# Expert loop of a mixture-of-experts encoder step: order of the work on three engines, weights split in three parts instead of two

**Profile.** How to read it: one execution, slowest core, us unless ns; L and a number is a source line. 1 busy time by engine, 2 the same in 40 slices (tenths; PEclk the granted TensorE clock), 3 DMA queues, 4 the chain that set the end, 5 groups by cost and what they waited for, 6 DMA issues and landing times.

```text
span 1420.8 us, 22301 instructions
## 1 busy us (share of the span) xinstructions
PE 1264.7 (89%) x8549; PEld 1130.7 (80%) x8549; DVE 796.2 (56%) x938; ACT 616.8 (43%) x819; POOL 67.5 (5%) x132
## 2 busy tenths in 40 slices
PE   5989999999999999999989989982788888888880
PEld 4989999999999999999989989982455555555550
DVE  4437374473755736547365444326567677677645
ACT  5434243343433434335343222232566666666632
POOL 0001010010100101001010000003000000000002
PEclk9999999999999999999999999965799999999995
DMA  5261121211121112121102235533888888888836
GB/s 186 95 208 54 58 71 61 72 47 61 65 67 56 61 61 65 53 71 61 63 22 80 80 103 164 211 136 127 293 319 322 321 323 325 316 329 328 313 126 220
DMA packets 49434, 212.80 MB, mean 150 GB/s; under 512 B 5920, under 2 KB 8496, under 8 KB 37104
## 3 DMA queue, kind: packets, MB, share of 16 engines
q1 hardware_dynamic: 41200, 194.05, 39.2%
q0 software_dynamic: 2928, 10.05, 2.1%
q10 hardware_dynamic: 5264, 8.13, 1.6%
HBM read 181.25 MB, written 30.96 MB: 149 GB/s over the span
## 4 chain that ended last, share of the span: by engine, by line
PE 78%; DVE 7%; ACT 6%; DMA 4%; issue 3%; POOL 1%; SPq 0%; ACTq 0%; DVEq 0%; POOLq 0%
PE proj L620 25%; PE proj L1337 15%; PE wideB L1358 6%; PE proj L987 5%; PE wideA L378 4%; PE proj L930 3%; PE wideB L370 3%; PE wideB L384 2%; PE wideA L1324 2%; DVE xbl L1426 2%; ACT xbh L1422 2%; PE small L987 2%; DMA wraw<-in_w_in 1%; PE small L1178 1%; POOL scr_rows L1783 1%
## 5 line engine op out<-in xcount | busy, mean ns | idle before, releaser
L620 PE MATMUL proj<-xnh,whi 128*128 128x288 f32 x1152 | 347.9, 302 | 11.1 <-DVE xnl L1868 6.3
L620 PE MATMUL proj<-xnl,whi 128*128 128x288 f32 x1152 | 347.2, 301 | 0.0
L620 PE MATMUL proj<-xnh,wlo 128*128 128x288 f32 x1152 | 347.0, 301 | 0.0
L620 PEld LDWEIGHTS proj<-xnh,whi 128*128 128x128 f32 x1152 | 217.9, 189 | 12.3 <-issue 5.7
L1414 DVE TENSOR_TENSOR elo<-eraw,ehi 128x4096 fp32r<-128x4096 f32 x64 | 214.6, 3354 | 19.8 <-ACT ehi L1404 19.8
L620 PEld LDWEIGHTS proj<-xnl,whi 128*128 128x128 f32 x1152 | 217.8, 189 | 0.0
L620 PEld LDWEIGHTS proj<-xnh,wlo 128*128 128x128 f32 x1152 | 217.8, 189 | 0.0
L1337 PE MATMUL proj<-ehi,xbh 128*80 128x512 f32 x256 | 111.0, 433 | 33.9 <-DVE xbl L1426 33.9
L632 DVE TENSOR_TENSOR wlo<-wraw,whi 128x1024 fp32r<-128x1024 f32 x72 | 95.1, 1321 | 58.1 <-ACT whi L628 57.1
L1404 ACT ACTIVATE ehi<-eraw 128x4096 fp32r<-128x4096 f32 x32 | 116.1, 3627 | 0.5
L1337 PE MATMUL proj<-elo,xbh 128*80 128x512 f32 x256 | 109.9, 429 | 0.0
(11 more groups left out here) (329 smaller groups left out, 2370.2 us busy)
## 6 DMA issues: line engine op xcount, KB each, us to landing
wraw<-in_w_in SPq DMA_DIRECT2D x72, 512.0 KB, 3.3
eraw<-in_w_gate SPq DMA_DIRECT2D x32, 1024.0 KB, 4.9
eraw<-in_w_up SPq DMA_DIRECT2D x32, 1024.0 KB, 7.2
eraw<-in_w_down SPq DMA_DIRECT2D x32, 1024.0 KB, 5.5
wraw<-in_w_out SPq DMA_DIRECT2D x24, 512.0 KB, 3.7
xb<-scr_rows SPq DMA_DIRECT2D x32, 320.0 KB, 6.0
scr_y<-yout SPq DMA_DIRECT2D x32, 320.0 KB, 5.7
scr_gate<-gate ACTq DMA_DIRECT2D x16, 288.0 KB, 2.1
```

Of the source, the lines that this page charges most:

```text
L620: mm = pe.matmul(out, w[:, kc, :], x[:, kc, hh * HALF:(hh + 1) * HALF], start=(j == 0), stop=(j == 23))
```

**Starting point.**

| | us |
|---|---|
| Median of 3 runs | 1423.37 (1412.16 to 1427.58) |
| Profiled execution | span 1420.8 |
| TensorE busy in the span | 1264.7 (89%) |
| VectorE, ScalarE busy in the span | 796.2 (56%), 616.8 (43%) |
| Expert loop, about 1000 to 1370: 1200 to 1250, TensorE / VectorE / ScalarE busy of 50.00 | 43.92 / 33.88 / 32.89 |
| The same stretch: granted TensorE clock, DMA share, GB/s | 0.93, 0.88, 320 |
| Ten experts by the chain of work, from one start of `xbh` (1200.80) to the tenth after it (1319.27) | 118.47, so 11.85 each |
| One `hid` product on VectorE (L1485), two hidden transposes on TensorE (L1346) | 0.42, 0.46 |
| One silu (L1432), one `hth` (L1436), one `htl` (L1490), one `yout` (L1444) | 0.38, 0.30, 0.32, 1.02 |

**Reference program.**

```python
# hier_moe, after the routing: t is 576 x 1024, 32 experts, hidden width 256
def step(acc, xs):
    wg, wu, wd, c = xs
    hdn = jax.nn.silu(t @ wg) * (t @ wu)
    return acc + c[:, None] * (hdn @ wd), None
```

**Modification.** The weights are split in three parts of 2048 columns (gate, up, down), each with its own arrival and its own step on ScalarE and VectorE. On TensorE the hidden transposes and the down product of b-1 and the row transposes of b+1 all stand inside the gate/up matmuls of b. The orders on ScalarE, VectorE and in the queue of loads are new as well.

```diff
+        PARTS = 3
+        def part_cols(part):
+            return slice(GU // 2 * part, GU // 2 * (part + 1)) if part < 2 else slice(GU, 24 * DE)
...
-        def gate_up(pe, b, k, between=None):
-            pe.wait_ge(e_low, 2 * b + 1)
-            pe.wait_ge(e_xl, b + 1)
-            wait(pe, e_hid, b - 1)
-            for j in range(3 * KC):
+        def gate_up(pe, b, k, j0, j1):
+            if j0 == 0:
+                pe.wait_ge(e_low, PARTS * b + 2)
+                pe.wait_ge(e_xl, b + 1)
+                wait(pe, e_hid, b - 1)
+            for j in range(j0, j1):
...
         def expert_tensor(pe, b, k, first=False, last=False):
-            if last:
+            gate_up(pe, b, k, 0, 6)
+            if not first:
+                hidden_turned(pe, b - 1, 1 - k)
+            gate_up(pe, b, k, 6, 15)
+            if not first:
                 down(pe, b - 1, 1 - k)
-            gate_up(pe, b, k, None if first or last else lambda: down(pe, b - 1, 1 - k))
+            gate_up(pe, b, k, 15, 21)
             if not last:
                 rows_turned(pe, b + 1, 1 - k)
-            hidden_turned(pe, b, k)
+            gate_up(pe, b, k, 21, 24)
...
         def expert_scalar(act, b, k, first=False, last=False):
+            if not first:
+                silu_gate(act, b - 1, 1 - k)
             if not last:
                 weights_high(act, b + 1, 1 - k, 0)
             if not first:
+                hidden_high(act, b - 1, 1 - k)
+            if not last:
+                weights_high(act, b + 1, 1 - k, 1)
+            if not first:
                 y_copy(act, b - 1, 1 - k)
             if not last:
-                weights_high(act, b + 1, 1 - k, 1)
-            silu_gate(act, b, k)
-            if not last:
                 rows_high(act, b + 1, 1 - k)
-            hidden_high(act, b, k)
+                weights_high(act, b + 1, 1 - k, 2)
...
-        def expert_vector(dve, b, k, last=False):
+        def expert_vector(dve, b, k, first=False, last=False):
+            if not first:
+                hidden_set(dve, b - 1, 1 - k)
             if not last:
                 weights_low(dve, b + 1, 1 - k, 0)
-            hidden_set(dve, b, k)
+            if not first:
+                hidden_low(dve, b - 1, 1 - k)
             if not last:
+                weights_low(dve, b + 1, 1 - k, 1)
                 rows_low(dve, b + 1, 1 - k)
-                weights_low(dve, b + 1, 1 - k, 1)
-            hidden_low(dve, b, k)
+                weights_low(dve, b + 1, 1 - k, 2)
...
-            def next_load(b, k):
-                sp.wait_ge(e_low, 2 * (b - 2) + 1)
-                gate_up_load(b, k, e_w[k])
+            def next_load(b, k, stored=None):
+                for half in range(2):
+                    sp.wait_ge(e_low, PARTS * (b - 2) + 1 + half)
+                    half_load(b, k, half, e_w[half][k])
                 sp.wait_ge(e_xt, b - 1)
                 rows_load(b, k)
-                sp.wait_ge(e_low, 2 * (b - 1))
+                if stored is not None:
+                    y_store(stored, k)
+                sp.wait_ge(e_low, PARTS * (b - 1))
                 down_load(b, k, e_wd[k])
```

More of the change, by code:

```diff
@@ L772, in encoder_layer @@
         spread_rows = sem("spread_rows")
-        e_w, e_wd = [sem("e_w0"), sem("e_w1")], [sem("e_wd0"), sem("e_wd1")]
+        e_w = [[sem("e_gate0"), sem("e_gate1")], [sem("e_up0"), sem("e_up1")]]
+        e_wd = [sem("e_wd0"), sem("e_wd1")]
         e_x = [sem("e_x0"), sem("e_x1")]
@@ L1157, in phase3_scalar @@
                     act.activation(tT[c % 2][:, :], wide(c)[:, :], ACT.Copy).then_inc(nx["copied"], 1)
-            for part in range(2):
+            for part in range(PARTS):
                 weights_high(act, 0, 0, part)
@@ L1269, in phase3_vector @@
             link(dve.tensor_copy(table[0:1, TB_FIRST:TB_FIRST + E], ex[0:1, 2, :]))
-            weights_low(dve, 0, 0, 0)
-            weights_low(dve, 0, 0, 1)
+            for part in range(PARTS):
+                weights_low(dve, 0, 0, part)
             link(dve.tensor_scalar(ex[:, 1, :], total, float(BR), None, ALU.is_gt))
@@ L1312, in phase3_vector @@
             assert chain[0] == ROUTE_STEPS, chain
-        DOWN_AT = 12
         GU = 16 * DE
+        PARTS = 3
+        def part_cols(part):
+            return slice(GU // 2 * part, GU // 2 * (part + 1)) if part < 2 else slice(GU, 24 * DE)
         def rows_turned(pe, b, k, arrived=None):
@@ L1325, in rows_turned @@
             mm.then_inc(e_xt, 1)
-        def gate_up(pe, b, k, between=None):
-            pe.wait_ge(e_low, 2 * b + 1)
-            pe.wait_ge(e_xl, b + 1)
-            wait(pe, e_hid, b - 1)
-            for j in range(3 * KC):
+        def gate_up(pe, b, k, j0, j1):
[4 more added lines that the diff above has]
+            for j in range(j0, j1):
                 c, term = divmod(j, 3)
-                if between and j == DOWN_AT:
-                    between()
                 x = (xbh, xbl, xbh)[term][k][:, c, :]
@@ L1338, in gate_up @@
                                stop=(j == 3 * KC - 1))
-            mm.then_inc(e_gu, 1)
+            if j1 == 3 * KC:
+                mm.then_inc(e_gu, 1)
         def hidden_turned(pe, b, k):
@@ L1350, in down @@
             pe.wait_ge(e_hl, b + 1)
-            pe.wait_ge(e_low, 2 * b + 2)
+            pe.wait_ge(e_low, PARTS * b + PARTS)
             wait(pe, e_y, b)
@@ L1388, in phase4_tensor @@
             expert_tensor(pe, EXPERTS - 1, 1, last=True)
+            hidden_turned(pe, EXPERTS - 1, 1)
             down(pe, EXPERTS - 1, 1)
@@ L1393, in further @@
                 rows_turned(pe, b, 0, arrived=(o_x, 16 * j + 16))
-                gate_up(pe, b, 0)
+                gate_up(pe, b, 0, 0, 24)
                 hidden_turned(pe, b, 0)
@@ L1400, in weights_high @@
         def weights_high(act, b, k, part, arrived=None):
-            if part == 0:
-                act.wait_ge(*(arrived or (e_w[k], 16 * (b - k) + 32)))
+            cols = part_cols(part)
+            if arrived:
+                act.wait_ge(*arrived)
+            elif part < 2:
+                act.wait_ge(e_w[part][k], 8 * (b - k) + 16)
+            else:
+                act.wait_ge(e_wd[k], 8 * (b - k) + 16)
+            if part < 2:
                 wait(act, e_gu, b - 1)
-                act.activation(ehi[k][:, 0:GU], eraw[k][:, 0:GU], ACT.Copy).then_inc(e_high, 1)
             else:
-                if not arrived:
-                    act.wait_ge(e_wd[k], 8 * (b - k) + 16)
                 wait(act, e_dn, b - 1)
-                act.activation(ehi[k][:, GU:], eraw[k][:, GU:], ACT.Copy).then_inc(e_high, 1)
+            act.activation(ehi[k][:, cols], eraw[k][:, cols], ACT.Copy).then_inc(e_high, 1)
         def weights_low(dve, b, k, part):
-            dve.wait_ge(e_high, 2 * b + 1 + part)
-            cols = slice(0, GU) if part == 0 else slice(GU, 24 * DE)
+            cols = part_cols(part)
+            dve.wait_ge(e_high, PARTS * b + 1 + part)
             dve.tensor_tensor(elo[k][:, cols], eraw[k][:, cols], ehi[k][:, cols].bitcast(F32), ALU.subtract)\
@@ L1467, in phase4_scalar @@
             expert_scalar(act, EXPERTS - 1, 1, last=True)
+            silu_gate(act, EXPERTS - 1, 1)
+            hidden_high(act, EXPERTS - 1, 1)
             y_copy(act, EXPERTS - 1, 1)
@@ L1472, in further @@
                 b = j + EXPERTS
-                weights_high(act, b, 0, 0, arrived=(o_w, 48 * j + 48))
-                weights_high(act, b, 0, 1, arrived=(o_w, 48 * j + 48))
+                for part in range(PARTS):
+                    weights_high(act, b, 0, part, arrived=(o_w, 48 * j + 48))
                 rows_high(act, b, 0)
@@ L1491, in hidden_low @@
                .then_inc(e_hl, 1)
-        def expert_vector(dve, b, k, last=False):
+        def expert_vector(dve, b, k, first=False, last=False):
+            if not first:
+                hidden_set(dve, b - 1, 1 - k)
             if not last:
                 weights_low(dve, b + 1, 1 - k, 0)
-            hidden_set(dve, b, k)
+            if not first:
+                hidden_low(dve, b - 1, 1 - k)
             if not last:
+                weights_low(dve, b + 1, 1 - k, 1)
                 rows_low(dve, b + 1, 1 - k)
-                weights_low(dve, b + 1, 1 - k, 1)
-            hidden_low(dve, b, k)
+                weights_low(dve, b + 1, 1 - k, 2)
         def phase4_vector(dve):
             rows_low(dve, 0, 0)
-            expert_vector(dve, 0, 0)
-            expert_vector(dve, 1, 1)
-            with dve.Fori(1, EXPERTS // 2 - 1) as i:
+            expert_vector(dve, 0, 0, first=True)
+            for b in range(1, 4):
+                expert_vector(dve, b, b % 2)
+            with dve.Fori(2, EXPERTS // 2 - 1) as i:
                 for k in range(2):
@@ L1510, in phase4_vector @@
             expert_vector(dve, EXPERTS - 1, 1, last=True)
+            hidden_set(dve, EXPERTS - 1, 1)
+            hidden_low(dve, EXPERTS - 1, 1)
             def further(j):
```

(22 more changed lines are left out.)

**Forecast.** The bound was a cycle through TensorE, ScalarE and VectorE program orders: 13.0 us per expert, likeliest 13.5 with the lower clock, against 11.85 before. +1.65 x 31 = 51 us gave 1472 us, range 1445 to 1502.

**Effect.** The kernel now needs 4.1% more time.

| | before | after |
|---|---|---|
| Median, us | 1422.74 (4 runs, 1412.16 to 1427.58) | 1480.39 (4 runs, 1479.93 to 1482.19) |
| Ratio to before, 95% interval | | 1.0414 [1.0364, 1.0464] |
| Span of the profiled execution, us | 1420.8 | 1478.3 |
| Start of `xbh` of expert 0 to that of expert 31, us | 363.2 (1001.8 to 1365.0) | 419.1 (1002.4 to 1421.5) |
| Mean of those 31 experts, us | 11.72 | 13.52 |

The kernel is slower by 58 us. The expert loop begins at the same time and is 55.9 us longer, so nearly all of the difference is there. In a stretch of fixed length every engine, and the DMA engines too, are now less busy: nothing was added that fills an engine, something makes them wait.

A forecast was written before the change was run, and what follows sets the result against it.

The forecast's parts named there:

- Where there was room before: Expert loop before: TensorE's own work 9.6 us, DMA engines about 10.4 us, of 11.85; 1.5 to 2 us to be won.
- The new cycle: Expert loop after: chain from `xbh` through third weight part, `hid` and matmuls to row transposes, 12.8 us, 13.0 with handovers.
- No slack behind it: The 9 matmuls before the down product: `htl` behind another `elo` part, 2.28 + 0.32 against 0.46 + 2.07 us.
- allowance for handovers: Expert loop after: some 0.03 us at each handover between engines, taking the cycle from 12.8 to 13.0 us.
- The clock: TensorE idle over 3 us per expert: lower clock at least as often, up to 1 us more; 13.0 to 14.0.
- The sum: Whole kernel: likeliest 13.5 us per expert, +1.65 x 31 = 51 us, giving 1472 us.
- The other side: ScalarE and VectorE far enough ahead, only row split exposed: 10.7 us per expert, 1387 us; faster by over 1% 0.07.
- The price of a part: One weight part in the cycle: `ehi` part 1.90 us on ScalarE, `elo` part 2.28 us on VectorE.

**Why the prediction was right.**

The main cause of the 58 us: the change puts the split of the down weights between the row split and the silu on ScalarE, and between the row split and the `hid` product on VectorE, where TensorE wants `hid` only 6 matmuls later; and it leaves one more weight part between `hid` and `htl`. At full clock an expert takes 13.06 us instead of 11.05. What shows it is the run with nothing changed but the places of those small operations: with the silu and `hid` ahead of the down weights' split, and `hth` and `htl` ahead of the next gate weights' split, the kernel took 1395.5 us instead of 1480.4, on the same TensorE order, the same three parts and the same queue of loads.

- **Where there was room before.** Said: TensorE's own work is 9.6 us of an expert and the DMA engines' 10.4, so 1.5 to 2 us of 11.85 are to be won. The run with the small operations moved came to 10.88 us for the mean expert, against 11.72, so the order with the least waiting won 0.84 us, half of that. Most of it is not waiting that was covered: at full clock an expert takes 10.95 us instead of 11.05, and the rest is nearly all the lower clock, which did not come. The DMA engines were busy for 0.98 of the time, and 0.98 x 10.95 is 10.7 us of an expert.
- **The new cycle.** Said: `xbh` 0.71, `ehi` part 1.90, `elo` part 2.28, `hid` 0.42, hidden transposes 0.46, 9 matmuls 2.07, down product 2.75, 6 matmuls 1.38, row transposes 0.86, in sum 12.8, and 13.0 us with handovers. The chain of waits names these pieces in this order. The cycle by itself shows in the run with only `hth` and `htl` moved: 12.80 us at full clock. The handovers that the sum adds are made up for by pieces that overlap (the `ehi` part starts 0.60 us after an `xbh` of 0.71). The cycle holds because ScalarE and VectorE start nothing ahead of its turn: in the trace the silu's input was ready at about 1203.3, and the silu started at 1205.05, when the `ehi` part was done. The Trainium skill says the same on its page "PSUM — Partial Sum Buffer", section "Engine vs sequencer instructions": "ScalarE/VectorE/GpSimdE queues are strict FIFO". By that rule, the trace agrees.
- **No slack behind it.** Said: the 9 matmuls before the down product give no slack, since `htl` stands behind another `elo` part (2.60 us on VectorE against 2.53 on TensorE). With the silu and `hid` alone moved ahead, the kernel took 1478.4 us, and the 2.0 us wait for `hid` came back as a 2.4 us wait for `htl`. With `hth` and `htl` alone moved, 1476.1 us. In experts at full clock the `htl` cycle was in fact the longer, by 0.26 us, and the sum went by the `hid` cycle. That 13.0 stands so close to the 13.06 measured is thus partly luck: its allowance for handovers stood in for the second cycle.
- **The clock.** Said: TensorE stands still for over 3 us of each expert, so the lower clock comes at least as often as in every second one and adds up to 1 us to the cycle, likeliest 0.5. Measured: 14 experts of 31 instead of 13, with 1.2 us each instead of 1.6, which is 0.55 us on the mean expert. The size came out, the reason is not borne out: TensorE's pauses in an expert grew from about 1 to about 3.1 us and the falls by one, and with only the silu and `hid` moved, 3.3 us of pauses went with 10 falls. The lower clock falls on the 9 matmuls behind the wait for `hid` (3.44 instead of 2.10 us). It cost 17 us of the loop after against 21 before, so it is no part of the loss. All of the 55.9 us are the longer cycle: 2.01 x 31 = 62, less 4 for the clock and 2.5 for the first expert, which is shorter.
- **The sum.** Said: 1472 us, from 13.5 us in an expert and 11.85 before. The mean expert took 13.52 after, as said, but 11.72 before: the 11.85 came from ten experts of which five had the lower clock, while in the whole loop 13 of 31 had it. That term, 0.13 x 31 = 4 us, is half of the 8 us that the forecast is short. Another 2 us lie outside the loop (57.7 us in all against 55.9 in it), and 2 in the adding up: the kernel before and 51 us make 1474, not 1472.
- **The other side.** Said: if ScalarE and VectorE were far enough ahead, only the row split would stay exposed, the clock would stay up and the time would be 1387 us. They were not, because the third part could not start ahead of `xbh` in their order. With the order changed so that `hid` no longer waits behind it, nor `htl` behind the next gate part, the kernel took 1395.5 us, with the clock up.
- **What was not the cause.** Three weight parts instead of two, with the new loads, in the old order: 1422.2 us against 1425.4 of the kernel before on that chip. The price of a part was the expected one too, 2.29 us on VectorE and 1.90 on ScalarE. The Trainium skill, page "VectorE: DVE Perf Modes", section "The TRN2 errata — SBUF-src ops pay a fixed extra latency per instruction", has 2291 ns measured for a float32 `tensor_tensor` of 2048 elements; the trace agrees (2287 in the mean).

**What to carry to other kernels.**

A software pipeline moves work on all engines at once, and its period is the longest cycle through all of their program orders, not the busiest engine's sum: write that cycle down, with one duration for each piece that stands between a result and its user. Work that has a whole period of time (here the split of the next weights) goes behind the short operations that the matmul engine waits for; even in the best run here one weight part between `hid` and `htl` still cost 0.20 us of an expert. When a wait is removed and the time stays, look for a second cycle of the same length before giving up the idea: here each of two moves alone brought 2 to 4 us, within the noise, and both together 85.

**What the runs showed of the hardware that was not expected.**

In these kernels the lower clock did not follow how much TensorE idles. The windows view of the kernel after shows one fall (us; busy time of TensorE's matmuls, its weight loads, VectorE, ScalarE and GpSimd; granted clock, DMA share, GB/s):

```profile
1206.00:1207.00 1.00, 0.00 (x0) 0.00 (x0) 1.00 (x1) 1.00 (x1) 0.00 (x0) 1.00 0.69 262
...
1208.00:1209.00 1.00, 1.00 (x4) 0.70 (x5) 1.00 (x1) 0.56 (x2) 0.00 (x0) 0.50 0.49 82
...
1212.00:1213.00 1.00, 1.00 (x6) 0.65 (x5) 0.86 (x1) 0.00 (x0) 0.00 (x0) 1.00 0.82 344
```

The granted clock is at 0.50, its level of 1.2 GHz, from the end of a 2.0 us pause until about 1211, and the 9 matmuls lie there. But the kernel before, with TensorE busy for 90.2 of 100 us, fell to that level in 13 experts of 31, and the changed kernel, busy for 79.1, in 14. With the silu and `hid` alone moved ahead, and pauses of 0.95 and 2.4 us, it was 10. The kernel with both moves, busy for 89.4 and with pauses of 1.02 and 0.20 us in an expert, never fell once it had come up at the start of the loop. In its loop that is 13 x 1.6 = 21 of the 26 us that it gained on the kernel before; the shorter cycle at full clock (10.95 instead of 11.05 us) gave only 3.

Nor do the pauses just before tell. In the kernel before, pauses of 0.25 and 0.94 us ended at 1202.41, with the two hidden transposes between them, and the matmuls became slow at 1203.40, 1.0 us after TensorE was at work again; the next expert had one pause of 1.18 us up to 1215.10, and its matmuls stayed fast. The clock also varies from one execution of a kernel to the next: on the chip of the experiments three runs of the kernel before had a mean granted clock of 0.947 to 0.949 and took 1412.6 to 1413.5 us, the other ten 0.937 to 0.940 and 1422.3 to 1428.4 us. So a difference of some 10 us between single executions of these kernels can be no more than that.

The Trainium skill, page "TensorE: Matmul & The Clock Gate", section "Why this matters for your kernels", ties such drops to idle gaps between bursts of matmuls. The fall shown above does stand right behind a gap, but why gaps of one length bring it in one expert or one kernel and not in another no run here shows.
